# Eight of twenty later modulation chunks through a fifth weight place, multiplied beside the first projections

**Profiler page.** The page is one execution under the profiler, slowest core; times in us unless marked ns, Lnnn a source line. Parts: engine busy times, 40 slices in busy tenths (PEclk is TensorE's granted clock), DMA queues, the critical chain, the costliest instruction groups (busy, mean ns, idle before and its releaser), DMA issues.

```text
span 2462.1 us, 35595 instructions
## 1 busy us (share of the span) xinstructions
PE 1769.9 (72%) x13100; PEld 848.3 (34%) x13100; DVE 1630.2 (66%) x3826; ACT 972.8 (40%) x2655; POOL 975.0 (40%) x898
## 2 busy tenths in 40 slices
PE   7998989997875859457665565776978755555655
PEld 5877655554542215112121122231633411111111
DVE  1543567969998666577766675775486666666665
ACT  3411146734444334235533453453354333333333
POOL 4013133434344434344444444443044454445442
PEclk9999998999998879778887788887989877777687
DMA  9168689999999999999999999998499999999997
GB/s 359 71 268 336 267 329 374 420 421 420 383 392 424 420 422 384 417 421 421 422 420 421 419 422 418 418 390 357 158 379 421 420 421 421 422 421 421 418 418 293
DMA packets 128367, 938.60 MB, mean 381 GB/s; under 512 B 17184, under 2 KB 18208, under 8 KB 21312
## 3 DMA queue, kind: packets, MB, share of 16 engines
q0 software_dynamic: 114800, 807.34, 79.6%
q1 hardware_dynamic: 13392, 128.97, 13.1%
HBM read 935.10 MB, written 1.15 MB: 380 GB/s over the span
## 4 chain that ended last, share of the span: by engine, by line
DMA 42%; PE 34%; DVE 11%; ACT 6%; issue 6%; POOL 0%; DVEq 0%; SPq 0%; POOLq 0%; ACTq 0%
DMA arena<-in_experts,expert_cur 37%; PE ps L2270 13%; PE ps L1277 11%; DVE arena L2352 4%; DMA last_slot<-in_experts,expert_cur 4%; ACT diag L2163 2%; PE ps L1910 2%; PE ps L1289 2%; PE ps L1302 2%; PE ps L1513 1%; ACT coef L2158 1%; PE ps L1494 1%; PE ps L1580 1%; ACT acts L2157 1%; ACT L2157 1%
## 5 line engine op out<-in xcount | busy, mean ns | idle before, releaser
L2270 PE MATMUL ps<-arena,diag 64*64 64x512 f32 x5464 | 982.4, 766 | 548.7 <-ACT diag L2163 548.4
L2141 POOL DMA_INDIRECT arena<-in_experts,expert_cur x683 | 804.0, 1177 | 1135.0 <-PE ps L2270 903.9
L2352 DVE CUSTOM_DVE_ANT_0 arena<-arena 128x1024 f32<-128x1024 f32 x683 | 838.1, 1228 | 506.1 <-DMA arena<-in_experts,expert_cur 489.9
L2270 PEld LDWEIGHTS ps<-arena,diag 64*64 64x64 f32 x5464 | 238.5, 158 | 1117.1 <-ACT diag L2163 805.3
L2157 ACT ACTIVATE acts<-dots 128x2 f32<-128x2 f32 (+1 forms) x386 | 78.6, 204 | 1001.7 <-DVE dots L2352 993.5
L2163 ACT ACTIVATE diag<-consts,coef 128x128 f32<-128x128 f32 x768 | 266.5, 393 | 12.9
L2270 PE MATMUL ps<-last_slot,diag 64*64 64x512 f32 x680 | 214.7, 759 | 52.5 <-ACT diag L2163 52.5
L2158 ACT ACTIVATE coef<-acts,gate_cur 128x1 f32<-128x1 f32 x768 | 184.9, 287 | 13.0
L1277 PE MATMUL ps<-wring 128*128 128x256 f32 (+2 forms) x568 | 144.6, 406 | 0.0
L2352 DVE CUSTOM_DVE_ANT_0 last_slot<-last_slot,arena 128x1024 f32<-128x1024 f32 x85 | 104.4, 1228 | 57.5 <-DMA last_slot<-in_experts,expert_cur 56.1
L2141 POOL DMA_INDIRECT last_slot<-in_experts,expert_cur x85 | 101.4, 1193 | 101.8 <-PE ps L2270 87.5
(11 more groups left out here) (408 smaller groups left out, 2001.7 us busy)
## 6 DMA issues: line engine op xcount, KB each, us to landing
wring<-in_w_mod SPq DMA_DIRECT2D x17, 2048.0 KB, 9.8
wring<-in_ev_w_in SPq DMA_DIRECT2D x16, 1024.0 KB, 11.7
arena<-in_w_mod SPq DMA_DIRECT2D x7, 2048.0 KB, 10.6
arena<-in_experts,expert_cur POOLq DMA_INDIRECT x683
wring<-in_ev_w_in SPq DMA_DIRECT2D x5, 2048.0 KB, 8.6
wring<-in_w_q SPq DMA_DIRECT2D x5, 2048.0 KB, 12.2
wring<-in_ev_w_out SPq DMA_DIRECT2D x3, 2048.0 KB, 13.4
arena<-in_ev_w_in SPq DMA_DIRECT2D x1, 2048.0 KB, 15.3
```

The source lines that it names most:

```text
L2141: nc.gpsimd.indirect_dma_start(ring_slot(slot), None, table, bass.IndirectOffsetOnAxis(ap=expert_cur[:, par, k:k + 1], axis=0),).then_inc( ...
L2270: last = nc.tensor.matmul(ps[rows_of(o), sum_bank(G // PH, odd, c), :], diag[rows_of(i), k % RING, rows_of(i)], ring_slot(RING_SLOT[G, k]) ...
L2352: ins = nc.vector.tensor_tensor_reduce(out=ring_slot(slot)[:, 0:D], in0=ring_slot(slot)[:, 0:D], in1=place, scale=1.0, scalar=0.0, op0=ALU ...
```

**Starting point.**

- median of three runs: 2462.57 us (2461.49 to 2463.18)
- the profiled execution: 2463.91 us, span 2462.1 us, mean granted PE clock 0.855
- busy over the span: PE 72%, DVE 66%, ACT 40%, POOL 40%
- the part that the change touches: 0 to about 283 us; the first gather of expert rows is issued at 323.8 us

**Reference program.**

```
mod_x = jnp.split(jax.nn.silu(c) @ w_mod[i] + b_mod[i], 6, axis=-1)
mod_c = jnp.split(jax.nn.silu(c_ctx) @ w_mod[i] + b_mod[i], 6, axis=-1)
hx = modulate(rms_norm(x, norm1[i]), mod_x[0], mod_x[1])
...
x = x + mod_x[2][:, None, :] * yx
hx2 = modulate(rms_norm(x, norm2[i]), mod_x[3], mod_x[4])
x = x + mod_x[5][:, None, :] * peer(hx2, p_w_q[i], p_keys[i], p_u[i], p_v[i])
```

**Patch.**

`MODS_FROM` is gone: `beside` takes a chunk in every stage from 0, so chunks 4 to 23 stand in stages 0 to 19. Chunks 4 to 11 (`N_APART = 8`) get a place of their own, number 4 (`APART`), made of three pieces that are free at that time: `last_slot` (2048 columns), `late` (1536) and 512 columns of `arena`. A load of it is three DMAs, and `mod_weights` waits for all three. Place 4 is one buffer: each load after the first waits for the chunk before it (`mod_done`). Chunks 12 to 23 rotate through the four old places. SP loads chunk 4 right after the latent tokens, ahead of three of the projections' chunks, and the others in the order `MODS_ORDER`.

```
-        if i >= MODS_FROM and n < len(MODS):
+        if n < len(MODS):
             part(n)
             n += 1
...
-MODS_FROM = 8
...
+N_APART = 8
+APART = 4
+MODS_ORDER = (5, 6, 7, 8, 12, 13, 9, 10, 14, 11, *range(15, 24))
...
-    loads += mods[N_COLUMNS:]
+    apart = mods[N_COLUMNS:N_COLUMNS + N_APART]
+    loads += mods[N_COLUMNS + N_APART:]
...
     loads = [(n, last, place) for (n, last), place in zip(loads, places)]
+    loads += [(n, last, APART) for n, last in apart]
...
+        apart_pieces = [last_slot[:, :], late[:, 0:1536], area(27136, 512)]
...
+        def mod_weights(eng, n):
+
+            name = ("mod",) + MODS[n]
+            slot, use, _ = load_at[name]
+            if slot != APART:
+                w = weights(eng, name).rearrange("p (k g n) -> p k g n", k=KT, g=4)
+                return [w[:, k] for k in range(KT)]
+            eng.wait_ge(w_landed[APART], 16 * len(apart_pieces) * use)
+            return [where[:, 512 * j:512 * j + 512].rearrange("p (g n) -> p g n", g=4)
+                    for where in apart_pieces for j in range(where.shape[1] // 512)]
...
-            sp.dma_start(weight_slot(slot), src).then_inc(w_landed[slot], 16)
+            if slot != APART:
+                sp.dma_start(weight_slot(slot), src).then_inc(w_landed[slot], 16)
+                return
+            at = 0
+            for where in apart_pieces:
+                sp.dma_start(where, src[:, at:at + where.shape[1]]).then_inc(w_landed[APART], 16)
+                at += where.shape[1]
...
                         sp.dma_start(x[:, 2:4, :], T["x"].rearrange("(t p) d -> p t d", p=P)).then_inc(x_landed, 16)
-                for n in range(N_COLUMNS, len(MODS)):
+                        load_mod(N_COLUMNS)
+                for n in MODS_ORDER:
                     load_mod(n)
```

More of the change, by code:

```diff
@@ L578, in build @@
         bank_free = [sem(f"bank_free{b}") for b in range(NBANK)]
-        w_landed = [sem(f"w_landed{i}") for i in range(4)]
+        w_landed = [sem(f"w_landed{i}") for i in range(5)]
         w_ab_landed = sem("w_ab_landed")
@@ L714, in build @@
         LOADS = weight_loads()
-        load_at, slot_uses, last_use = {}, [0] * 4, [None] * 4
+        load_at, slot_uses, last_use = {}, [0] * 5, [None] * 5
         for name, last, slot in LOADS:
@@ L1901, in mod_pe @@
         def mod_pe(pe, n):
-            w = weights(pe, ("mod",) + MODS[n]).rearrange("p (k g n) -> p k g n", k=KT, g=4)
+            w = mod_weights(pe, n)
             if n >= 2:
@@ L1910, in mod_pe @@
                     last = nc.tensor.matmul(ps[32 * g:32 * g + 2, 6 + n % 2, 0:P], sT[:, 2 * k:2 * k + 2],
-                                            w[:, k, g, :], start=(k == 0), stop=(k == KT - 1))
+                                            w[k][:, g, :], start=(k == 0), stop=(k == KT - 1))
             last.then_inc(mod_done, 1)
```

**Outcome.** Change in run time: +0.24%.

| | before | after | ratio, 95% interval |
|---|---|---|---|
| median of 22 runs each | 2462.88 us (2457.47 to 2466.25) | 2468.49 us (2462.28 to 2473.68) | 1.0024 [1.0018, 1.0030] |
| span of the profiled execution | 2462.1 us | 2464.4 us | one execution each |
| first gather of expert rows issued | 323.76 us | 329.22 us | one execution each |

A forecast was written before the change was run, and what follows sets the result against it. The prediction took PE to set the pace in all three stretches of stages. Its terms, 13.2 + 6.0 + 1.5 + 0 - 16.9, gave +3.8 us and a time of 2466.4 us, with a range of 2459 to 2474.

The forecast's parts named there:

- eight chunks in stages 0 to 7: Stages 0 to 7: multiplying chunks 4 to 11 there costs PE 13.2 us, 0.14 for the first and 13.0 for seven.
- waits for the fifth place: Stages 4 to 6: PE waits for loads into place 4 (APART), 5.0 us of it in stage 5; together 6.0 us.
- half rate behind the long wait: Behind stage 5's wait of 5.0 us, PE's clock drops towards the lower level, costing 1.5 us.
- stages 8 to 19: Middle stretch: same number of chunks and mixer pieces, so no change; 0 us, bounds -3 and +3.
- stages 20 to 27, at L1174: Late stages without chunks: L1174 on DVE begins 16.9 us earlier, bounds 14.9 and 18.9.
- the wait for ACT ahead of the XBX of level 64: Stages 20 to 27: without chunks, PE waits 0.55 us for an input that ACT copies.
- three pieces instead of one copy: Loads of place 4: two further issues of 0.33 us lie under the transfer; landing costs 0 to 0.3 us, taken as 0.1.
- a middle stretch that changes by more than 3 us: Stages 8 to 19: one of the prediction's stated signs that it would be wrong.
- The half rate did not last: Rival, behind stage 5's wait: half rate lasts, costing 5.1 us instead of 1.5; +7.4 us in all, chance 0.20.
- the queue kept its order: Rival, SP's queue: chunk 9 lands in spite of chunks 12 and 13 ahead; -2.0 us in all, chance 0.12.
- the change does what it says: Rival to this: stages 20 to 27, held by DVE and ACT, give only 10 us; +10.7 in all, chance 0.03.
- The holes read as late instructions: Rival, stages 8 to 19: two thirds of the 10.8 us of holes and 5.1 of clock loss vanish; -6.8, chance 0.10.

The follow-up runs named there:

- e2: Kernel after without the loads of chunks 5 to 11, which multiply chunk 4's weights; 2458.96 us, ratio 0.9984 to the kernel before.
- e1: Kernel after with chunk 13's load issued behind chunk 9's instead of ahead of it; 2467.64 us, ratio 1.0016 to the kernel before.
- e4: Kernel after without the loads of chunks 16 to 23, which multiply the weights of chunks 12 to 15; 2455.51 us, ratio 0.9967 to the kernel before.
- e3: Kernel after with chunks 12 to 23 spread over stages 8 to 27 instead of 8 to 19; 2457.92 us, ratio 0.9978 to the kernel before.
- after_again: The kernel after, unchanged, measured and profiled a second time; 2469.92 us, ratio 1.0022 to the kernel before.
- e1_order_again: Kernel after with chunk 13's load behind chunk 9's, measured and profiled a second time; 2467.98 us, ratio 1.0019 to the kernel before.
- e5: Kernel after with both chunk 13's load behind chunk 9's and chunks 12 to 23 spread over stages 8 to 27; 2456.54 us, ratio 0.9972 to before.

**Why the prediction came out as it did.**

*Point by point.* The forecast was +3.8 us. The first trace gives, at L1174/L1197, 268.38 to 274.45, +6.07, and at the first gather +5.46; the second +8.13 and +8.74; the medians +5.6. That the first trace and the medians agree so well is in part luck. The terms, each against the one profile of before:

| term | predicted | first profile | second | from, in the first |
|---|---|---|---|---|
| eight chunks in stages 0 to 7 | 13.2 | 13.7 | 13.7 | e2's 13.56 for seven, and 0.14 for the one in the hole |
| waits for the fifth place | 6.0 | 7.5 | 6.3 | 1.47 + 5.22 + 0.85 |
| half rate behind the long wait | 1.5 | 1.4 | 1.7 | 3.23 against 1.86 |
| stages 8 to 19 | 0 | +1.3 | +3.4 | 74.66 against 73.40 |
| stages 20 to 27, at L1174 | -16.9 | -17.3 | -17.2 | 268.38 - 228.92 against 274.45 - 252.25 |

In the first profile they add up to +6.6; stage 1 begins 0.75 us earlier than the first term has it (95.45, where 96.06 + 0.14 was due), and 0.2 us of stages 1 to 7 is in no term: +6.05. Behind L1197 another 0.6 us comes back before the gathers. In the second they add up to +7.9, with 0.2 us in no term.

*The mechanism was right.* The PE work of eight chunks costs in stages 0 to 7 what e2 shows it to cost. The queue keeps its order, and chunk 9 stands behind chunks 12 and 13: 5.22 and 5.82 us where 5.0 was worked out; e1 takes most of that wait away by the order alone. The half rate is short. Stages 20 to 27 give 17.3 and 17.2, with the wait for ACT ahead of the XBX of level 64 where it was foreseen (0.48 us for 0.55).

*What was mis-sized.* By the interval the change costs 4.4 to 7.4 us, so 3.8 was somewhat too low; in which term the rest lies differs from one execution to the next. In the first profile it is the waits and the middle. The wait in stage 4 was 1.47 us for some 0.5. The step "three pieces instead of one copy ... I take 0.1" allowed up to 0.3 us for the landing, but SP was held for 1.73 us in the issue of a piece, and chunk 8's load took 137.41 - 127.83 = 9.6 us from issue to use instead of 8.3 to 8.8. Seven profiles load chunk 8 in this way. In three of them its second piece was held, for 1.73 us (the kernel after), 1.75 (e4) and 1.53 (e3), and PE waited in stage 4 for 1.47, 1.76 and 1.11 us. In the other four the third was held, for 1.05 to 1.49 us, and PE waited for 0.46 us in e1 and not at all in after_again, e1_order_again and e5. The prediction took 0.33 us for each further issue; the trace of before has a longer one for a load right behind another, inside the row of 33.14 us in the earlier trace rows:

```profile
122.81 0.87 SPq L737 DMA_DIRECT2D wring<-in_w_mod  x1
```

The wait in stage 6 was 0.85 and 0.44 us for 0.4. The sum of the waits thereby stands at the upper bound, 7.5, in the first profile, and near the forecast, 6.3, in the second. Second, stages 8 to 19 were put at 0. The five profiles that have the late chunks as in the kernel after give, against the 73.40 us of before, +1.3 and +3.4 for the kernel after, -0.2 and -0.3 for e1, and +0.6 for e2. So 0 was as good a value as one execution lets one read, and its bounds of 3 were slightly too narrow: by its own sign, a middle stretch that changes by more than 3 us, the prediction would be wrong in the second profile. Together these terms bring the time from "within 0.2%", which had the larger chance, to just beyond it.

*The rivals.* The half rate did not last, the queue kept its order, the change did what it says. The holes read as late instructions did not go away in this change (12.3 us after 10.8), but e3 and e4 show that they can. The argument against that rival, "density and DMA traffic stay", was half right: e4 keeps the density and loses most of the holes, so they need the traffic. With the rows of before alone I could not tell the two apart.

*Left open.* Why SP's issue of one piece now and then takes 1 to 1.7 us; what links weight traffic to PE's holes; and the size of e1's gain. The share of the DMA engines alone does not set the holes: before, stages 20 to 27 had 2.8 us of them in 38.27 at 0.99, which is less per microsecond than the 10.8 in 72.32 at 0.88.

**What to carry to other kernels.**

Moving work from one stretch that an engine bounds to another stretch that the same engine bounds gives back at most what its own waits and holes were worth; here 3.9 us were to be had (e2) and the new waits took more. A single buffer that is reloaded each turn needs its load to fit between two uses with slack, and the in-order queue ahead of it counts as part of the load. Before moving matmuls, ask how the transfers that feed them are spread: the same chunks over 20 stages instead of 12 were worth 11 us (e3). And before a small term is explained, profile the same kernel twice: here two of the five terms differed by 1.2 and 2.2 us.

**What the runs showed of the hardware that was not expected.**

- Loads of weights beside a dense stream of small matmuls leave holes in it that no semaphore explains: 12.3 us in 74.66 us at a DMA share of 0.83, 2.7 us in 58.39 at 0.31, with the same 12 instruction fetches (the kernel after and e4). The granted clock went from 0.93 to 1.00 as the holes went.
- A load in three pieces is not three issues of even length: in the kernel after, the first piece's issue took 0.33 us of SP's time each time, the others between 0.43 and 1.73 us, and which of these is held differs from one execution to the next (chunk 8's second piece in one profile, its third in the other).
- PE's waits for the fifth place differ between executions of one kernel: 7.5 and 6.3 us for the kernel after, 3.3 and 6.6 us for e1.
- Waits of like length in the dense stream of stage 5 did not all cost clock: over the next 3.5 us it was 1.00 behind 1.23 us (e1) and 2.43 us (e1_order_again), 0.64 behind 2.28 us (e5), and 0.50 to 0.59 behind 5.08 to 6.32 us (e3, e4 and the kernel after twice).
